# Hybrid encoder block: earlier filter loads, x2 behind the second x1 projection, memory tokens earlier in the weight queue

### What does this kernel compute?

```
h = RMSNorm(x); p = h @ W_in
    columns of p: conformer value | gate (2 x 1024), hyena v, x1, x2 (3 x 1024)
conformer: value * sigmoid(gate) -> centred depthwise conv (31) -> LayerNorm -> swish
hyena:     centred short conv (3) on v, x1, x2;
           z = x2 * conv2(x1 * conv1(v)), conv1 and conv2 with implicit two-sided
           filters of 256 taps (sin-MLP, exponential decay, normalized), by FFT
x += concat(conformer, hyena) @ W_out
x += CrossAttention(RMSNorm(x), RMSNorm(mem))      4 heads, 256 memory tokens
x += ConvGLU-FFN(RMSNorm(x))                       d_ff 5632, gate conv (3)
final RMSNorm
```

### Which lines change?

It has three parts. First, GpSimd issues the loads of the next round's filter weights, and of the second decay, ahead of the round's sum. Second, the last four x2 pieces are streamed and used behind proj3; with them the x2 copies and the x2 half of the short convolution move behind, W_out adds up in banks 2 and 3, and turn(3), transform(3) and the first wait for z take other places among the W_out pieces. Third, the CONFORMER slot is given up, the DECAY slot takes pieces up to the third of W_out (piece 42) only, and the memory tokens stand in the queue in front of the third q piece (58, before: the seventh, 62) and wait for piece 42 and for the conformer's activations.

```diff
@@ piece_stream
     order += [("proj2", 0), ("x2", 0), ("x2", 1), ("proj2", 1), ("x2", 2), ("x2", 3), ("proj2", 2), ("proj2", 3)]
+    order += [("proj3", q) for q in range(4)]
     order += [("x2", n) for n in range(4, 8)]
-    order += [("proj3", q) for q in range(4)]
@@ slots
-SLOTS_AT = tuple(5 + 8 * n for n in range(10)) + (85, 93, 101, 109, 117, 149, 157)
+SLOTS_AT = tuple(5 + 8 * n for n in range(10)) + (85, 93, 101, 109, 117, 149)
...
-           SPECTRUM1: PIECE_AT["proj2", 3], SPECTRUM2: PIECE_AT["proj3", 2], DECAY: PIECE_AT["proj1", 3],
-           CONFORMER: PIECE_AT["proj3", 1]}
-MEM_AT = Q0 + 6
+           SPECTRUM1: PIECE_AT["proj2", 3], SPECTRUM2: PIECE_AT["proj3", 2], DECAY: PIECE_AT["proj1", 3]}
+LAST_PIECE_THERE = OUT0 + 2
+MEM_AT = OUT0 + 18
...
-        usable = [slot for slot in free_at if slot not in (DECAY, CONFORMER) or i < Q0]
+        usable = [slot for slot in free_at if slot != DECAY or i <= LAST_PIECE_THERE]
...
-        short_product = at("short_product", 161.125, [P, 8, LIVE, SHORT])
+        short_product = at("short_product", 175.25, [P, 8, LIVE, SHORT])
@@ SyncE
-                elif slot == CONFORMER:
-
-                    sp.wait_ge(conf_done, 8)
-                    sp.wait_ge(x2_done, 1)
...
-                sp.wait_ge(piece_used, HELD[(DECAY, CONFORMER)[t]] + 1)
+                if t == 0:
+                    sp.wait_ge(piece_used, HELD[DECAY] + 1)
+                else:
+
+                    sp.wait_ge(conf_done, 8)
@@ GpSimd
             for f in range(FILTERS):
-                sum_filter(f)
                 if f + 1 < FILTERS:
                     load_w_filt(pool, f + 1)
                 if f == 1:
                     load_decay(pool, 1)
+                sum_filter(f)
@@ TensorE
-            def project(e, q):
+            def project(e, q, first=0, last=4):
...
-                    for t in range(4):
+                    for t in range(first, last):
...
-                multiply_piece(w, 2 if e == 0 and q == 0 else 0, 4).then_inc(piece_used, 1)
+                mm = multiply_piece(w, 2 if e == 0 and q == 0 else 0, 4)
+                if last == 4:
+                    mm.then_inc(piece_used, 1)
...
             project(2, 3)
+            transform_own(0, 1)
+
+            project(3, 0)
+            turn_own(0, 1)
+            channel_sum(0)
+            turn(2)
+            project(3, 1, 0, 2)
+            channel_sum(1)
+            transform(2)
+            project(3, 1, 2, 4)
+            project(3, 2)
+            project(3, 3)
             x2_piece(4)
             x2_piece(5)
-            transform_own(0, 1)
             x2_piece(6)
+            transform_back(1)
             x2_piece(7)
-            turn_own(0, 1)
-            channel_sum(0)
-
-            turn(2)
-            project(3, 0)
-            channel_sum(1)
-            pe.wait_ge(x2_tok_copied, 1)
-            turn_half(x2_tok, 0, x2_turned)
-            transform(2)
-            project(3, 1)
-            project(3, 2)
-            transform_back(1)
-            project(3, 3)
 
             for k in range(KT):
                 if k == 0:
-                    pe.wait_ge(x2_copied, 1)
+                    pe.wait_ge(proj_scaled, PROJECTIONS)
+                elif k == 1:
+                    pe.wait_ge(x2_tok_copied, 1)
+                    turn_half(x2_tok, 0, x2_turned)
+                    turn(3)
+                elif k == 3:
+                    transform(3)
+                elif k == 8:
                     pe.wait_ge(z_done, 1)
-                elif k == 4:
-                    turn(3)
-                elif k == 6:
-                    transform(3)
                 elif k == 12:
...
-                wide(OUT0 + k, y_t[:, k, :], 0, k == 0, k == KT - 1, residual=True)
+                wide(OUT0 + k, y_t[:, k, :], 2, k == 0, k == KT - 1, residual=True)
@@ ScalarE
             copy_own(0, 1)
-            act.wait_ge(piece_used, PIECE_AT["x2", 7] + 1)
-            act.activation(x2_tok[:, :], ps[:, 0, :], ACT.Copy, scale=win_rstd[:, 0:1]).then_inc(x2_tok_copied, 1)
             copy_turned(2)
...
             copy_back(1)
             center(3)
+            act.wait_ge(piece_used, PIECE_AT["x2", 7] + 1)
+            act.activation(x2_tok[:, :], ps[:, 0, :], ACT.Copy, scale=win_rstd[:, 0:1]).then_inc(x2_tok_copied, 1)
+            act.wait_ge(x2_turned, 1)
+            act.activation(x2_t[:, :, :].rearrange("p a b -> p (a b)"), ps[:, 0, :], ACT.Copy).then_inc(x2_copied, 1)
             copy_turned(3)
@@ VectorE
+            multiply_spectra(2)
+            scale_projection(3)
+            outer_taps(3)
+            gate_by_x1(1)
+
             dve.wait_ge(x2_copied, 1)
...
             gate_by_x2(0, 1)
-            multiply_spectra(2)
-            scale_projection(3)
-            outer_taps(3)
-            gate_by_x1(1)
             multiply_spectra(3)
...
-                    dve.tensor_tensor(half, ps[:, (2 if n else 0) + b, :], half, ALU.add).then_inc(xs_added, 1)
+                    dve.tensor_tensor(half, ps[:, 2 + b, :], half, ALU.add).then_inc(xs_added, 1)
```

More of the change, by code:

```diff
@@ L80 @@
 FFN0 = PIECE_AT[FFN_ORDER[0]]
-SLOTS_AT = tuple(5 + 8 * n for n in range(10)) + (85, 93, 101, 109, 117, 149, 157)
+SLOTS_AT = tuple(5 + 8 * n for n in range(10)) + (85, 93, 101, 109, 117, 149)
 FIRST_SLOTS = 10
-TOKENS0, TOKENS1, SPECTRUM0, SPECTRUM1, SPECTRUM2, DECAY, CONFORMER = range(FIRST_SLOTS, len(SLOTS_AT))
+TOKENS0, TOKENS1, SPECTRUM0, SPECTRUM1, SPECTRUM2, DECAY = range(FIRST_SLOTS, len(SLOTS_AT))
 JOIN_AT = {TOKENS0: PIECE_AT["proj3", 1], TOKENS1: PIECE_AT["proj3", 3], SPECTRUM0: PIECE_AT["proj2", 1],
-           SPECTRUM1: PIECE_AT["proj2", 3], SPECTRUM2: PIECE_AT["proj3", 2], DECAY: PIECE_AT["proj1", 3],
-           CONFORMER: PIECE_AT["proj3", 1]}
-MEM_AT = Q0 + 6
+           SPECTRUM1: PIECE_AT["proj2", 3], SPECTRUM2: PIECE_AT["proj3", 2], DECAY: PIECE_AT["proj1", 3]}
+LAST_PIECE_THERE = OUT0 + 2
+MEM_AT = OUT0 + 18
 def slot_plan():
@@ L748, in _ @@
             project(2, 3)
-            x2_piece(4)
-            x2_piece(5)
             transform_own(0, 1)
-            x2_piece(6)
-            x2_piece(7)
+            project(3, 0)
             turn_own(0, 1)
@@ L757, in _ @@
             turn(2)
-            project(3, 0)
+            project(3, 1, 0, 2)
             channel_sum(1)
-            pe.wait_ge(x2_tok_copied, 1)
-            turn_half(x2_tok, 0, x2_turned)
             transform(2)
-            project(3, 1)
+            project(3, 1, 2, 4)
             project(3, 2)
+            project(3, 3)
+            x2_piece(4)
+            x2_piece(5)
+            x2_piece(6)
             transform_back(1)
-            project(3, 3)
+            x2_piece(7)
             for k in range(KT):
                 if k == 0:
-                    pe.wait_ge(x2_copied, 1)
+                    pe.wait_ge(proj_scaled, PROJECTIONS)
[6 more added lines that the diff above has]
+                elif k == 8:
                     pe.wait_ge(z_done, 1)
-                elif k == 4:
-                    turn(3)
-                elif k == 6:
-                    transform(3)
                 elif k == 12:
@@ L1050, in _ @@
                            scale=1.0 / CONF).then_inc(ln_root_done, 1)
-            act.wait_ge(x2_turned, 1)
-            act.activation(x2_t[:, :, :].rearrange("p a b -> p (a b)"), ps[:, 0, :], ACT.Copy).then_inc(x2_copied, 1)
             copy_odd(2)
```

### What did one profiled run look like?

One profiled execution on the slowest core, in us unless ns is written; L12 is line 12 of the kernel. 1 busy time (PEld: TensorE's weight loads), 2 busy tenths in 40 slices (PEclk: granted clock), 3 DMA queues, 4 the chain that ended last, 5 costly groups with the idle time before them and its releaser, 6 DMA issues.

```text
span 902.3 us, 6895 instructions; the slowest of 8 cores (895.0 to 902.3 us)
## 1 busy us (share of the span) xinstructions
PE 705.7 (78%) x2948; PEld 302.1 (33%) x2948; DVE 216.4 (24%) x271; ACT 96.8 (11%) x149; POOL 55.9 (6%) x52
## 2 busy tenths in 40 slices
PE   4999889999999997889977666666766666666665
PEld 3764445575752332446322111111211111111111
DVE  3865557783425110210001000000000000000001
ACT  2221121002210510101001010000000000000010
POOL 2323220220200000001000000000000000000000
PEclk9999987888888999989999999999999999999999
DMA  8999986648486899999999999999999999999994
GB/s 251 297 346 297 355 280 207 232 141 292 160 276 228 268 332 342 346 330 327 345 347 330 344 341 348 327 341 347 344 325 338 349 335 335 345 344 333 337 347 181
DMA packets 40438, 277.16 MB, mean 307 GB/s; under 512 B 5047, under 2 KB 5080, under 8 KB 7768
## 3 DMA queue, kind: packets, MB, share of 16 engines
q1 hardware_dynamic: 38496, 271.35, 88.8%
q0 software_dynamic: 1440, 5.24, 2.2%
q10 hardware_dynamic: 472, 0.13, 0.1%
HBM read 276.44 MB, written 0.26 MB: 307 GB/s over the span
## 4 chain that ended last, share of the span: by engine, by line
DMA 59%; PE 33%; DVE 4%; ACT 1%; issue 1%; POOL 1%; ACTq 0%; DVEq 0%; SPq 0%
DMA slot<-weights 55%; PE ps L521 12%; PE ps L481 6%; PE ps L470 4%; PE ps L565 3%; PE ps L865 2%; DMA decay_sb<-decay 2%; PE ps L825 2%; DMA w_filt_sb<-w_filt 1%; DMA w_sb<-w 1%; PE ps L596 1%; PE ps L630 1%; PE ps L553 1%; POOL taps L417 1%; PE ps L644 0%
## 5 line engine op out<-in xcount | busy, mean ns | idle before, releaser
L481 PE MATMUL ps<-slot,xf_t 128*64 128x512 f32 x704 | 173.5, 614 | 92.6 <-DMA slot<-weights 92.3
L521 PE MATMUL ps<-xg_all,slot 128*128 128x256 f32 x512 | 128.6, 416 | 0.6 <-DVE xg_all L1197 0.4
L470 PE MATMUL ps<-slot,h_ff 128*64 128x512 f32 x352 | 85.2, 604 | 48.1 <-DMA slot<-weights 46.9
L481 PEld LDWEIGHTS ps<-slot,xf_t 128*64 128x64 f32 x704 | 44.3, 138 | 214.3 <-DMA slot<-weights 141.4
L521 PEld LDWEIGHTS ps<-xg_all,slot 128*128 128x128 f32 x512 | 106.9, 210 | 25.1 <-issue 8.2
L470 PEld LDWEIGHTS ps<-slot,h_ff 128*64 128x64 f32 x352 | 22.3, 136 | 110.2 <-DMA slot<-weights 66.1
L1499 DVE TENSOR_TENSOR ffn_product<-ps,par 128x384 f32<-128x384 f32 x11 | 6.1, 558 | 188.3 <-PE ps L913 188.3
L1134 ACT ACTIVATE gate_val<-ps,rstd_masked 128x512 f32<-128x512 f32 x11 | 7.6, 687 | 358.6 <-PE ps L481 358.6
L1510 DVE TENSOR_TENSOR h_ff<-ps,gate_silu 128x128 f32<-128x128 f32 x11 | 3.2, 293 | 175.6 <-ACT gate_silu L1140 175.6
L470 PE MATMUL ps<-slot,o_t 128*64 128x512 f32 x128 | 30.1, 601 | 10.9 <-DMA slot<-weights 10.8
L470 PE MATMUL ps<-slot,q_t 128*64 128x512 f32 x128 | 30.3, 601 | 9.0 <-DMA slot<-weights 8.3
(11 more groups left out here) (197 smaller groups left out, 555.7 us busy)
## 6 DMA issues: line engine op xcount, KB each, us to landing
slot<-weights SPq DMA_DIRECT2D x251, 1024.0 KB, 32.9
mem_sb<-mem_n SPq DMA_DIRECT2D x2, 1024.0 KB, 10.7
xg_all<-x_all_t SPq DMA_DIRECT2D x3, 512.0 KB, 13.7
w_filt_sb<-w_filt POOLq DMA_DIRECT2D x6, 256.0 KB, 9.8
slot<-weights SPq DMA_DIRECT2D x2, 512.0 KB, 9.2
decay_sb<-decay SPq DMA_DIRECT2D x1, 1024.0 KB, 23.6
skip_sb<-skip POOLq DMA_DIRECT2D x4, 256.0 KB, 9.5
decay_sb<-decay POOLq DMA_DIRECT2D x1, 1024.0 KB, 16.6
```

The source lines that it names most:

```text
L470: mm = pe.matmul(ps[rows(g), banks + b, :], stationary, w[:, c:c + HALF], start=start, stop=stop)
L481: mm = pe.matmul(ps[rows(g), bank, :], stationaries(k, g), w[:, c:c + HALF], start=start and k == 0, stop=stop and k == 1)
L521: mm = pe.matmul(ps[:, bank + t // 2, (t % 2) * S:(t % 2 + 1) * S], w[:, c:c + P], xg_all[:, 4 * q + k, :], start=(q == 0 and k == 0 and t ...
```

### What were the times without the change?

| what | us |
|---|---|
| runs of the kernel before | 906.88, 902.23, 906.48 (median 906.48) |
| the profiled execution, its own time | 904.54 |
| its span on core 6, the slowest (the eight cores: 895.0 to 902.3) | 902.3 |
| TensorE busy, matmuls | 705.7 (78%) |
| VectorE / ScalarE / GpSimd busy | 216.4 / 96.8 / 55.9 |
| moved by DMA | 277.16 MB, 307 GB/s over the span |

### Did it help?

New time over old: 0.9736, so faster.

Against 904.54 to 906.88 us, the changed kernel took 880.66 us in the profiled execution and 881.16 in another: a ratio of **0.9736 to the kernel before, 95% interval 0.9685 to 0.9787**, 24 us less. The forecast was 889 (17.4 less), with 876 to 898 as range. Executions in which the cores of one die ran at a lower granted clock than the others' (here two more, of 908.39 and 910.46 us) are left out of every ratio; where too few remain there is none, and then spans are compared core by core, among cores of equal mean clock.

The account below looks back on a forecast made before the run. Weight transfers bound the kernel from 295 us, so an earlier queue restart ends it sooner. Filter loads (9.5) plus order and memory wait (7.9) save 17.4 us from 906.48: 889 us, range 876 to 898.

Parts of the forecast that it names:

- Filter loads, 9.5: Around the filter loads, TensorE's waits of 0.89, 2.09 and 4.96 us and 1.53 us of slow matmuls go: 9.5 us.
- lands at 87.1: The decay transfer, issued near 70.5 us instead of 78.84, lands at 87.1, so folding ends 3.9 us sooner.
- The price, taken as 0: 1.5 MiB entering a full queue 8 to 13 us sooner push weights back 0 to 4.7 us; taken as 0.
- The clock's start, left at 126: The 0.81 clock stretch still starts at 126 us; starting there with earlier work would gain 1.8 us more.
- t: TensorE's last use of the second projection's x1 pieces, when the queue restarts for good: 245.1 us, 235.6 with filter loads.
- Order and memory, 7.9: Moving x2 work behind the second x1 projection and ending the memory-token wait together end the kernel 7.9 us sooner.
- The small waits and the stall: New TensorE waits: own-token transform 0.5 us, third transform 0.4; stall ahead of the x1 turning 1.9, costing nothing.
- The MiB price: After the restart, weights load at 3.114 us per MiB, over 203.5 MiB to the last piece.
- 2: Filter loads gain nothing because the next wait ends as late: 898.5 us, chance 0.06.
- 3: The new wait ahead of the x1 turning is long and idles the queue: 895 us with 7 more, chance 0.05.
- 5, no low stretch: The 0.81 clock does not come: 866 us if nothing else binds, half the gain taken, 878; chance 0.10.
- 4, the early low clock: The 0.81 clock starts early, up to the program's start: 915 us, 911.0 from 18 us; chance 0.06.

Follow-up runs that it names:

- Experiment 3: Changed kernel with GpSimd's two inverse-transform loads issued in the third round instead of the first; 869.3 us at full clock, 11.9 below the kernel before.
- experiment 2: Changed kernel with filter and decay loads put back behind the sums, leaving new x2 order and early memory tokens; 0.9973 of before, -2.2 us at full clock.
- experiment 5: Changed kernel once more, unaltered, on another chip; no ratio, median 904.65 us; at full clock 866.7 us, 11.2 below the kernel before.
- experiment 7: Kernel before with early filter loads and early memory tokens, x2 in its old order; 862.4 us at full clock, 15.5 below the kernel before.
- experiment 1: Kernel before with only the filter-weight and decay loads moved ahead of the sums; 871.4 us at full clock, 9.8 below the kernel before.
- experiment 10: Kernel before with early memory tokens alone, late filter loads and old x2 order; 878.2 us at full clock, 6.8 below the kernel before.
- experiment 6: Changed kernel with memory tokens and the seventeenth slot as before, keeping early filter loads and new x2 order; 865.5 us at full clock, 12.4 below before.
- experiment 8: Changed kernel with inverse-transform loads in the third round and the inverse transform one x2 piece earlier; 868.9 us at full clock, 9.0 below before.
- experiment 4: Changed kernel with only the fourth filter's weights loaded behind the sum again; 0.9971 of before, 877.9 us at full clock, 3.3 below before.
- experiment 11: Kernel before, unaltered, run again for a second trace; cores shown took 903.7 us and 891.5 us.

### Why was the prediction right, and where it was not?

**Filter loads, 9.5.** The size is right, -9.8 at full clock, the parts are not, so the agreement is in part luck. In the changed profile 0.89 + 4.96 + 1.53 went, and of the 2.09 only 0.42: 7.8. The step "lands at 87.1" failed: it kept the decay's 16.62 us, while on the same queue the inverse transform's and the third filter's loads now stood close ahead. Between 67.4 and 93.8 us GpSimd's loads, 2.23 MB with the skip, got 84 GB/s of some 320. Experiment 3 shows this cause. The price, taken as 0 for 1.5 MiB that come sooner, is 2.0 MiB with the third filter's weights; no wait of TensorE for a weight piece is to be seen between 80 and 150 us on any core, so 0 held.

**The clock's start, left at 126.** The work from the fourth filter's projection piece to the turning behind the first transform took 149.35 - 120.63 = 28.7 us before and 136.68 - 112.47 = 24.2 after, with the same wait of 1.6 us in it. The rows of before, of which the text so far had none:

```profile
120.63 7.48 PE L521 MATMUL ps<-xg_all,slot 128*128 128x256 f32 x32
...
143.75 5.78 PE L565 MATMUL ps<-v_tok,dft_sb 128*128 128x512 f32 x8 [1.61 <-ACT k_norm L978]
149.35 0.70 PE L651 MATMUL ps<-ident,u_tok 128*128 128x128 f32 x4
```

That is 4.5 us from the clock, where the range had allowed 1.8. Of these, 2.1 lie in the eight matmuls behind the wait (5.78 and 3.67 us): before, the clock there is below 0.81, at a mean of 0.66 from 143 to 150 us. With the 7.8 it makes 12.3 of the 13.0 by which t came sooner than 245.1; 0.7 is not accounted for.

**Order and memory, 7.9: the step that failed.** At 0.81 t did come as summed (experiment 2: 245.6 on core 5, forecast 245.1 without the filter loads). But the sum took the order and the memory wait as one gain, and never asked what each would give alone. By its own price the answer was there. Behind the old t stand 4 MiB less, 4 x 3.114 = 12.5 us; the order moves 13.6 us of TensorE work behind t and adds 0.9 of waits: a gain of 0.2 at a clock of 0.81, and at full clock, where the work is 13.6 x 0.81 = 11.0, a loss of 2.4. Measured at full clock: a loss of 4.3 on one chip (experiments 5, 7) and of 4.6 across two. In the profiles of 5 and 7 t comes 10.8 us sooner in the mean and the rest takes 14.1 longer, 12.4 of it for the 4 MiB. With the low stretch from 140 us the two end alike: 872.7 to 878.4 us in the changed kernel's first profile, 874.8 and 877.2 on two cores of experiment 7. The memory wait alone is worth 5.7 (experiments 1, 7, across two chips) to 6.8 (experiment 10). Without early memory tokens the order does gain 2.6 (experiments 1, 6, across two chips), as it hides the same wait. What makes the loss 2 us larger than 2.4 is not shown: at full clock the stall ahead of the x1 turning is 2.34 us, and the clock falls behind it (to a mean of 0.72 from 235 to 240 us on core 0 of experiment 5), but experiment 8, with a stall of 0.76, ends no sooner.

**The small waits and the stall.** Forecast 0.5, 0.4 and 1.9; measured 0.46, 0.47 and 1.60. The attention stage held: the queue's longest wait there was 22.4 us, had 20.3, and the DMA share is 1.00 throughout.

**The MiB price.** 3.100 instead of 3.114 for 203.5 MiB: 2.8 of the 3.0 us by which the end lay nearer to t. That is luck, and a bias: the price was read on the slowest core of before, which moves 337 GB/s from 295 to 850 us where six of its other seven have 339 to 341. In the other profiles it is 336 to 341 GB/s, 331 on two cores whose clock is low there, and a per cent of 630 us is 6.

**The rivals.** 2 did not happen. 3 happened in small. 5, no low stretch, happened on many cores, and cost as its half-way estimate had it: some 12 us in experiment 5 and 13 in experiment 7 between a core with a late low stretch and one without, where the estimate had 11. 4, the early low clock, happened too, on single pairs of cores: 10 to 16 us more than a late one in experiment 5, where a start at 18 us had 22; but these cores were no longer at 0.81 from 200 us on, which the rival did not have. The Trainium skill, TensorE: Matmul & The Clock Gate, Part 1, "Seeing it yourself", has it by die and for as long as the load lasts. The traces agree with the level and, on some cores, with the early start; against it, in experiment 5 two cores of a die are low before 30 us and the other two are not, and in experiment 4 core 0 is back at 1.00 from 200 us, TensorE 52.34 of 58 us busy.

So of the 24 us some 11 are what the change brings at full clock (15.5 without the new order). The rest is not split by any run: 4.5 us are the low stretch, which in the first execution began 15 us later on all eight cores, 2.8 the MiB price, and some 5.5 stay open, though by the figures above the work moved behind t is worth 2.6 more at 0.81 than at full clock. So 889 came near the measured time with one step wrong and with these terms not in it: in part that is luck. Experiments 1, 2 and 4 tie the start of the low stretch to the gap in TensorE's work: where the stretch begins between 120 and 145 us, it begins at 122 to 127 with the gap and at 140 to 142 without. But it also begins before 30 us, at 92 to 94 us ahead of the gap (experiment 11), after 190 us, or not at all. What decides between these is open.

### What carries over to other kernels?

When two edits remove the same hole, price each alone: the sum of a restart must hold what is left to load behind it as well as its time, and moving heavy work behind the restart only gains if that work takes longer than the pieces moved with it. A transfer issued 8.6 us sooner landed only 1.6 us sooner here, behind other loads on its own queue: add up the bytes ahead of it. And a clock read from one profile is one draw; compare cores of equal clock before you believe a per cent.

### What did the runs show of the hardware?

Pairs of cores differ in one execution: no low stretch, an early one or a late one, with spans from 863.8 to 891.9 us in experiment 5. On one chip of four the clock went between 0.81 and 1.00 several times in the first 80 us, and the kernel before took 897.3 us there, 8 to 13 less than on the others. A low stretch ran from 126 to some 287 us before and from 140 to some 300 in the first profile of the changed kernel. GpSimd's queue got 84 GB/s of some 320 while SyncE's had transfers waiting.
